# Moving the skip product of an S5 scan behind the next state input, into the output's PSUM bank

### What is the reference?

```python
def s5_chunked(u, ab_re, ab_im, bb_re, bb_im, c_re, c_im):
    """u: (B,L,G,Hg) float32. x_t = Ab x_{t-1} + Bb u_t ; y_t = Re(C x_t). Returns (B,L,G,Hg)."""
    ...

def s5_branch(h, w_in, lam_re, lam_im, log_step, b_re, b_im, c_re, c_im, d, w_glu, b_glu):
    b_, l_, _ = h.shape
    u, z, xq = split_cols(h @ w_in, [SEQ_WIDTH, MIX_WIDTH, XA_WIDTH])
    ab_re, ab_im, bb_re, bb_im = s5_discretize(lam_re, lam_im, log_step, b_re, b_im)
    uf = u.astype(jnp.float32)
    y = s5_chunked(uf.reshape(b_, l_, S5_GROUPS, S5_GROUP), ab_re, ab_im, bb_re, bb_im,
                   c_re.astype(jnp.float32), c_im.astype(jnp.float32))
    y = y.reshape(b_, l_, SEQ_WIDTH) + d.astype(jnp.float32) * uf
    ...
```

### What was edited?

The skip product of round q is computed later, behind `bu(q + 1)` in round q, and is written to the free part of the bank that `y(q)` will use, once the output of round q - 2 has been read there. VectorE masks it behind the scans of round q, after it has added the output of round q - 1, and no longer together with the four reads of banks 0 to 3. `skip` has one buffer and not two. `bu` waits itself for the reads of the round before, and `y` for the new semaphore `skip_ready`.

```diff
-        skip, own = sb("skip", [P, 2, P]), sb("pair_diag", [P, P])
+        skip, own = sb("skip", [P, P]), sb("pair_diag", [P, P])
...
-        skip_ps = k.ps[:, 0, 2 * S:3 * S]
...
                     pe.wait_ge(half_out, q // 2 + 1)
+                    if q:
+                        pe.wait_ge(bu_used, q)
                     for c in range(2):
...
                     pe.wait_ge(bs_in[q % 2], 16 * (q // 2 + 1))
-                    if q:
-                        pe.wait_ge(bu_used, q)
+                    if q >= 2:
+                        pe.wait_ge(y_out, q - 1)
                     for c in range(2):
-                        last = pe.matmul(skip_ps, b_sm[:, q % 2, c, :],
+                        last = pe.matmul(k.ps[:, 4 + q % 2, 2 * S:3 * S], b_sm[:, q % 2, c, :],
                                          cb[:, q % 3, c, 0].rearrange("p j g -> p (j g)"), start=(c == 0), stop=(c == 1),
                                          skip_group_check=True)
                     last.then_inc(skip_done, 1)
 
                 def y(q):
-                    pe.wait_ge(bu_used, q + 1)
+                    pe.wait_ge(skip_ready, q + 1)
                     pe.wait_ge(rotated, q + 1)
-                    if q >= 2:
-                        pe.wait_ge(y_out, q - 1)
                     out = k.ps[:, 4 + q % 2, :]
-                    pe.matmul(out[:, 0:S], skip[:, q % 2, :], u_of(q)[:, 0, :], start=True, stop=False, skip_group_check=True)
+                    pe.matmul(out[:, 0:S], skip[:], u_of(q)[:, 0, :], start=True, stop=False, skip_group_check=True)
...
                 for j in range(4):
                     quarter(j)
-                skip_product(0)
                 bu(0)
...
                     quarter(now[1])
                     if q < N - 1:
-                        skip_product(q + 1)
                         bu(q + 1)
+                    skip_product(q)
                     for j in now[2:]:
                         quarter(j)
...
-                    dve.tensor_tensor(t_im[:], vr, sin[b][:], ALU.mult)
-                    dve.tensor_tensor(skip[:, b, :], skip_ps, own[:], ALU.mult).then_inc(bu_used, 1)
+                    dve.tensor_tensor(t_im[:], vr, sin[b][:], ALU.mult).then_inc(bu_used, 1)
                     dve.drain()
...
                         dve.tensor_tensor_scan(z_im[:, j, :], d, z_im[:, j, :], 0.0, ALU.mult, ALU.add)
+                    dve.wait_ge(skip_done, q + 1)
+                    if q:
+                        take_y(q - 1)
+                    dve.tensor_tensor(skip[:], k.ps[:, 4 + b, 2 * S:3 * S], own[:], ALU.mult).then_inc(skip_ready, 1)
                     dve.drain()
...
                     dve.tensor_tensor(e_im, e_im, t_im[:], ALU.add).then_inc(rotated, 1)
-                    if q:
-                        take_y(q - 1)
                     dve.drain()
                 take_y(N - 1)
```

More of the change, by code:

```diff
@@ L2512, in stage_s5_scan @@
         names = ("own_in", "ab_bar_ready", "bu_done", "bu_used", "angle_ready", "frac_ready", "turn_ready",
-                 "table_used", "rotated", "skip_done", "y_done", "y_out", "first_half_done", "half_out")
+                 "table_used", "rotated", "skip_done", "skip_ready", "y_done", "y_out", "first_half_done", "half_out")
         (own_in, ab_ready, bu_done, bu_used, angle_ready, frac_ready, turn_ready, table_used, rotated, skip_done,
-         y_done, y_out, half_done, half_out) = (k.sem(f"s5_{x}") for x in names)
+         skip_ready, y_done, y_out, half_done, half_out) = (k.sem(f"s5_{x}") for x in names)
         N = 16
```

### Where does the old version spend its time?

One profiled execution on the slowest core, in us unless ns is written; L12 is line 12 of the kernel. 1 busy time (PEld: TensorE's weight loads), 2 busy tenths in 40 slices (PEclk: granted clock), 3 DMA queues, 4 the chain that ended last, 5 costly groups with the idle time before them and its releaser, 6 DMA issues. The chain is left out here.

```text
span 1457.7 us, 24354 instructions
## 1 busy us (share of the span) xinstructions
PE 1357.5 (93%) x10107; PEld 1020.4 (70%) x10107; DVE 636.1 (44%) x1172; ACT 282.7 (19%) x637; POOL 259.3 (18%) x243
## 2 busy tenths in 40 slices
PE   5999999999888986887799999999999999999998
PEld 2476556666556654645368788888888888888887
DVE  2545533100100110010534327376299999986563
ACT  2223121110100110010111032110244444320000
POOL 0000100000000000000365540099333343000000
PEclk9999999999998999999999999999999999999999
DMA  9855769999999999999743343556564444333440
GB/s 398 326 232 212 298 267 403 426 426 427 424 426 426 424 426 424 425 426 426 269 156 116 129 160 122 196 180 216 193 214 171 169 161 163 131 146 143 173 172 31
DMA packets 50826, 388.21 MB, mean 266 GB/s; under 512 B 6288, under 2 KB 21392, under 8 KB 29088
## 3 DMA queue, kind: packets, MB, share of 16 engines
q1 hardware_dynamic: 48128, 381.35, 65.5%
q10 hardware_dynamic: 2592, 5.31, 1.0%
HBM read 379.76 MB, written 6.88 MB: 265 GB/s over the span
## 5 line engine op out<-in xcount | busy, mean ns | idle before, releaser
L1490 DVE TENSOR_TENSOR ada_part<-ada_part,ps 64x256 f32<-64x256 f32 x32 | 13.5, 423 | 418.1 <-ACT ada_part L1445 418.1
L2590 PE MATMUL ps<-hT,ring 128*128 128x256 f32 x768 | 174.3, 383 | 1.0 <-PEq L2029 1.0
L2590 PEld LDWEIGHTS ps<-hT,ring 128*128 128x128 f32 x768 | 143.3, 190 | 24.5 <-issue 4.3
L1558 POOL TENSOR_SCALAR end_stat<-end_ss 128x1 f32<-128x1 f32 x2 | 0.9, 472 | 492.2 <-ACT expert L1548 492.2
L1445 ACT ACTIVATE ada_part<-ps 64x256 f32<-64x256 f32 x32 | 12.1, 377 | 326.5 <-PE ps L1395 326.5
L1358 PE MATMUL ps<-memT,hT 128*128 128x256 f32 x192 | 54.8, 449 | 17.5 <-DMA hT<-in_mem_quarters 16.7
L267 PE MATMUL ps<-ring,hT 128*128 128x512 f32 x160 | 69.8, 593 | 0.0
L1061 PEld LDWEIGHTS ps<-sel,tokens 128*128 128x128 f32 x544 | 62.0, 192 | 8.0 <-issue 8.0
L1878 PE MATMUL ps<-ring,zT 128*128 128x256 f32 x288 | 66.8, 379 | 0.0
L1061 PE MATMUL ps<-sel,tokens 128*128 128x64 f32 x544 | 64.3, 276 | 0.7 <-DVE sel L1070 0.7
L1358 PEld LDWEIGHTS ps<-memT,hT 128*128 128x128 f32 x192 | 42.9, 229 | 27.2 <-DMA hT<-in_mem_quarters 18.6
(11 more groups left out here) (654 smaller groups left out, 2558.1 us busy)
## 6 DMA issues: line engine op xcount, KB each, us to landing
ring<-in_weights SPq DMA_DIRECT2D x69, 2048.0 KB, 8.1
expert<-in_experts SPq DMA_DIRECT2D x36, 2048.0 KB, 23.8
ring<-in_experts SPq DMA_DIRECT2D x35, 2048.0 KB, 23.6
expert_room<-in_experts SPq DMA_DIRECT2D x12, 2048.0 KB, 22.5
late_room<-in_experts SPq DMA_DIRECT2D x12, 2048.0 KB, 23.9
hT<-in_mem_quarters SPq DMA_DIRECT2D x20, 512.0 KB, 22.8
s_c_bar<-c_bar_out ACTq DMA_DIRECT2D x16, 256.0 KB, 2.6
c_bar<-s_c_bar SPq DMA_DIRECT2D x16, 256.0 KB, 2.8
```

Source lines behind the costliest of these rows:

```text
L1490: dve.tensor_tensor(act_s, gate, h_ps[w3_out, :], ALU.mult).then_inc(act_ready, 1)
L2590: last = pe.matmul(out[:, f, :], w[:, kk, (2 * h + f) * P:(2 * h + f + 1) * P], k.hT[:, kk, :], start=(kk == 0), stop=(kk == KD - 1))
```

### How long did it take before?

| | |
|---|---|
| time, median of 3 runs | 1461.77 us (1459.49 to 1462.11) |
| profiled execution, its own time | 1459.49 us |
| its span | 1457.7 us, granted TensorE clock 0.98 |
| busy in the span | PE 93%, PEld 70%, DVE 44%, ACT 19%, POOL 18% |

### Faster or slower?

Slower: a run takes 0.97% more time than it did.

| | before | after |
|---|---|---|
| time, median | 1461.59 us | 1475.66 us (1472.38 to 1480.08, 13 runs) |
| ratio | | 1.0097, 95% interval 1.0079 to 1.0115 |
| in us, by the ratio | | +14.2 (+11.5 to +16.8) |
| profiled execution, its span | 1457.7 us | 1473.8 us |
| granted TensorE clock, whole span | 0.98 | 0.975 |

The kernel is slower by 14.2 us, where 9.2 us were forecast (1471 us); 1475.66 us lies just above the range of 1465.5 to 1475.

A forecast was written before the change was run, and what follows sets the result against it. TensorE and VectorE were both taken as full in the scan loop, so stalls add to the end: 3 x 2.5 + 1.9 + about 0.3 = 9.7 us, less about 0.5, giving 1471 us, range 1465.5 to 1475.

The forecast's parts named there:

- nothing hides in the loop: S5 scan loop: TensorE busy 201.73 of 202.00 us and VectorE also full, so any TensorE stall is added to the end.
- rounds 0, 4, 8 and 12 stall: Two-quarter rounds: the rotation waits for the late skip product; y stalls 2.5 us each, about 1.9 in round 0.
- The last round: End of the scan loop: a stall of about 0.3 us was counted for it.
- The rest of the sum: Scan loop stalls: 3 x 2.5 + 1.9 + about 0.3 = 9.7 us, less about 0.5.
- the 0.5 us taken off: Round 0: bu(0) starts one skip product of 0.5 us earlier, so about 0.5 us comes off the sum.
- VectorE's operations keep their length: VectorE in the loop: 0.47 us for the y update, 0.28 for the mask, about 6.2 us of work before y.
- the strongest case it made for no slowdown: Two-quarter rounds: earlier bu and the 0.28 us mask moved give lead, stalls of hundreds of ns, 1462.5 us; within 0.2%: 0.09.

### Why was the prediction right in direction and too small?

**The main cause.** The change makes the kernel 14.2 us slower (ratio 1.0097, 1.0079 to 1.0115) because it puts VectorE's mask and rotation behind a skip product that TensorE issues only after a quarter of the input projection (8 matrix products) and the next round's state input (`bu`), in a loop where TensorE had no slack. The output `y` waits for the rotation, so TensorE stalls. With only the skip product put back to right behind y, the kernel took 1.0025 times the time before: 10.5 of the 14.2 us are gone (9.4 of 13.85 in the loop of the traces). These 10.5 us are of two kinds: late starts of y, and TensorE's lower clock behind them, which alone is about 5 us.

**That nothing hides in the loop: right.** TensorE was busy 201.73 of 202.00 us before. Of the 14.2 us, 13.85 stand in the loop of the two traces (218.46 and 232.31 us).

**That rounds 0, 4, 8 and 12 stall, and by which wait: right; the size was too large.** These rounds have two quarters and the others three. The prediction said that the rotation starts 7.6 us after y(11) in round 12 and that y then stalls 2.5 us, as only one quarter lies between. Measured were 7.62 us (1223.24 to 1230.86) and a stall of 1.94 us. The rest of the way was shorter than the old trace had it: from the rotation's start to the next y were 4.59 us and not 5.1. The rotation alone took 4.80 to 5.32 us in rounds 2 to 13 before and 4.44 us in each of them after, and 3.92 us in both kernels in rounds 14 and 15, where GpSimd does nothing beside it; so it met less of GpSimd's work than before. All five stalls sum to 8.3 us (1.03, 1.95, 1.94, 1.94 and 1.42), and the prediction had 9.7.

**The last round: mis-sized.** It was given 0.3 us and stalled 1.42. Round 15 has three quarters, but no next state input, and only one quarter stands behind its skip product, so it behaves like a two-quarter round.

**The clock: the term that was missing.** The sum took TensorE's work behind a stall at its old duration. But from y(12) on the granted clock was 0.62 over 2.2 us and 0.81 over the next 4.5, a mixture of 1.2 and 2.4 GHz, after an idle stretch of 1.94 us; sixteen products of y took 1.06 us and not 0.65, a quarter 4.51 and not 3.72. Each of the intervals behind the three stalls of 1.9 us was 15.24 to 15.27 us and not 13.64. When three useless products filled 1.3 us of each of these stalls, y came no sooner, yet the clock stayed at 1.00, the intervals were 13.64 us, and the loop was 4.97 us shorter (ratio 1.0069 instead of 1.0097, thus 4.1 us by the timed runs, whose intervals overlap). The Trainium skill, "TensorE: Matmul & The Clock Gate", section "Part 1: The HAM clock gate (the "warmup" mystery)", describes two clock levels, of which activity earns the faster one. The traces here agree: the stalls with work in them kept the faster level, and just behind the loop of the changed kernel, after the stall of 1.42 us and a pause between stages, the granted clock is 0.50 over 3 us:

```profile
1277.00:1280.00 3.00, 3.00 (x7) 2.46 (x8) 2.92 (x3) 2.99 (x2) 0.00 (x0) 0.50 0.95 396
```

**The rest of the sum: close, in part by luck.** Without the clock the sum was 9.2 us (9.7 less 0.5), and with the stalls filled the loop was 227.34 - 218.46 = 8.88 us longer. But the terms behind it offset each other. The stalls of rounds 4, 8 and 12 were 0.6 us shorter each than forecast, and the last was 1.1 us longer; a stall cost some 0.16 us beyond its idle time (from y to y 2.10 us more, with a stall of 1.94); and the 0.5 us taken off because `bu(0)` starts one skip product earlier come back at the end, where the last skip product now stands (y(15) came 2.03 us later behind y(14) than before, with a stall of 1.42).

**That VectorE's operations keep their length: wrong.** The prediction took them from the old trace, and the strongest case it made for no slowdown counted the mask taken off ahead of the scans as lead. In the changed kernel the rotation got shorter, as said, but the first addition behind the reads of PSUM got longer: 1040 ns in the mean, against 780 before, while the reads of PSUM beside it stay at 680. Both the mask and the y update have left the place between the rotation and that addition, and so it meets a GpSimd subtraction that it used to follow. With only the y update moved its mean was 866 ns, and with the y update put back, so that only the mask is gone from there, 841. In the changed kernel this isn't a net loss, as VectorE was busy 188.68 us in the loop and not 191.62. It is one with the skip product right behind y, where VectorE never waits for it: VectorE was busy 195.70 us with the same operations, its rounds took 12.9 us in the mean against 12.6, y still stalled 3.9 us, and the loop was 4.4 us longer than before. The two additions are 2.4 of these 4.1 us. With most of the work that GpSimd does for `bu` left out of that kernel VectorE was busy 183.47 us, the stalls were gone and the time was that of the kernel before (ratio 1.0002); so a faster VectorE suffices, but this run left the subtraction in place and doesn't single out a collision. The Trainium skill, "SBUF — State Buffer", section "SBUF: two separate sides", has VectorE and GpSimd take turns at one pair of ports where a VectorE operation has two SBUF inputs and GpSimd reads SBUF; the longer addition and the unchanged PSUM reads agree with it. The y update ahead of the rotation costs 1.8 us when moved alone (ratio 1.0012), and putting it back into the changed kernel leaves 11.4 of the 14.2 us.

**What stays open.** The parts don't add up one by one: the collisions depend on when each round starts, and where VectorE waits for a late product it has fewer of them. With the skip product put ahead of `bu`, the loop was 7.25 us longer than before, where 4.8 were expected (6.0 us by the timed runs, 3.8 to 8.3). And when a stall lowers the clock isn't settled: one of 1.87 us left it at 1.00 and one of 1.88 us, in the same run, lowered it to 0.72. Likewise the stall of 1.42 us in the last round and the pause between the stages left 0.50 over the next 3 us in the changed kernel, and 1.00 in the one with the filled stalls.

### What carries over to other kernels?

Where two engines both fill a loop, look at how much work of the other engine lies between a producer's new place and its consumer's deadline, round by round: the rounds with the least filler decide, and they are not always the short ones by count. Price a new stall of TensorE by its length and then ask once more what the work behind it costs at the lower clock, here 1.7 us for a stall of 1.9: in these loops five of the six stalls of 1.87 to 2.22 us had this cost, and none of those up to 1.50 us. Filling the stall with useless products is a quick test of that part. Operations that read PSUM on VectorE can shelter GpSimd work beside them, so moving them away can lengthen their neighbours though no work is added.

### What did the runs show of the hardware?

- A stall of 1.9 us lowered the granted clock to 0.62 over 2.2 us and 0.81 over the next 4.5 in round 12 of the changed kernel, and rounds 4 and 8 were slowed as much; stalls of 1.50 us and less did not in the loop. Adding 1.3 us of work inside each of these stalls made the loop 5.0 us shorter.
- A VectorE addition of 128 x 512 with both inputs in SBUF took 1.64 us beside a GpSimd subtraction and 0.69 us alone; a VectorE operation of the same size with one input in PSUM took 0.68 us in both cases.
